# Two recurrent stages on one core: one weight split, one wait and some filler tiles placed anew, and a second accumulator bank

### What is the reference?

```python
# block 1: the RWKV recurrence, two heads of 64 to a turn, 8 turns (x and h are 256 x 2048)
proj = rms_norm(x) @ w_in                       # the columns of turn i+1 are computed within turn i
state = state * w_t + sa[..., None] * b_t + v_t[..., None] * k_t
y = state @ r_t                                 # done by chunks of 128 tokens with a triangular inverse
x = x + concat(y_dsa, y_rwkv) @ w_out           # the share of turn i-1 is added within turn i

# block 2: the gated delta rule, two value heads to a turn, 8 turns, and windowed attention
proj = rmsnorm(h) @ w_in
sol = triangular_solve(a_strict, rhs)           # u, w
v_new = u - w @ state
o = (q * exp(g)) @ state + qk @ v_new
state = state * exp(g_last) + (k * exp(g_last - g)).T @ v_new
h = h + concat(y_a, y_b) @ w_out
```

### Which lines change?

In the RWKV turns VectorE's first low split of a turn (`feed1(0)`) comes ahead of the token shift and the mix and no longer behind them. TensorE's wait for `s_y` comes behind `feed1(8)` and no longer ahead of it. Two tiles of half 9 move from before the second chunk's update to behind its right-hand side, and two tiles of half 11 move ahead of the wait for y. In the delta turns pair 5 (halves 10 and 11) gathers in `pm[:, 4]` and is counted by a semaphore of its own, and two tiles of half 13 move ahead of the wait for the state.

```diff
--- before.py
+++ after.py
@@ -207,7 +207,7 @@
         EV_AB = plus(EV_T1, 6 * RWKV_P - 6, 4 * RWKV_P, 0)
         EV_DN0 = plus(EV_AB, 1, 0, 0)
         EV_T2 = plus(EV_DN0, 2, 2, 2)
-        EV_SC = plus(EV_T2, 11 * DN_H - 5, 6 * DN_H, DN_H - 1)
+        EV_SC = plus(EV_T2, 10 * DN_H - 5, 6 * DN_H, DN_H - 1)
         EV_SOUT = plus(EV_SC, 32, 32, 32)
         Y_T1, Y_T2, Y_SC = 1, 17, 33
         SUMMED = [8, 8, 5, 12, 15]
@@ -345,6 +345,18 @@
 
         (q_b, q_c, q_cu, q_z, q_a), _ = areas(0, [(3, S), (3, S), (3, S + 2), (3, S), (3, S)])
 
+        def bank2(j):
+
+            return gp[:, 2, :] if j == 10 else pm[:, 4, :] if j == 5 else gp[:, 0, :]
+
+        def copied(j):
+
+            return s_evac[2] if j == 10 else sem("s_dn_copied") if j == 5 else s_evac[0]
+
+        def copies(j, i):
+
+            return EV_T2[2] + i if j == 10 else i if j == 5 else EV_T2[0] + 10 * i + j - (j > 5) - (j > 10)
+
         def fed(j):
             if j < 6:
                 return w_raw[:, j, :] if j < 4 else w_v0 if j == 4 else w_z
@@ -487,8 +499,7 @@
             def added(j, i):
                 if (i, "F", 2 * j + 1) not in T2_AT:
                     return
-                bank = 2 if j == 10 else 0
-                pool.wait_ge(s_evac[bank], EV_T2[2] + i + 1 if bank else EV_T2[0] + 11 * i + min(j + 1, 11))
+                pool.wait_ge(copied(j), copies(j, i) + 1)
                 G.tensor_tensor(fed(j), head[:, 0:S], head[:, S:2 * S], ALU.add).then_inc(sem("s_fed"), 1)
 
             def turn2(i, last=False):
@@ -851,15 +862,17 @@
                                        start=c == 0, stop=True)
                     ins.then_inc(sem("s_rw_mrhs"), 1)
                     if c == 0:
+                        feed1(8, p, last)
                         pe.wait_ge(s_y, Y_T1 + 2 * p + 1)
-                        feed1(8, p, last)
+                    else:
+                        feed1(9, p, last, (6, SUB))
                     pe.wait_ge(sem("s_rw_rhs"), NT * p + c + 1)
                     for hd in range(2):
                         o = slice(c * P + 64 * hd, c * P + 64 * hd + 64)
                         ins = T.matmul(pm[:, 4, o], r_Y[:, 2 * hd + c, :], r_rhs[:, c, 64 * hd:64 * hd + 64], start=True,
                                        stop=True)
                     ins.then_inc(sem("s_rw_mU"), 1)
-                    feed1(9 + c, p, last)
+                    feed1(9 + c, p, last, (0, (6, SUB)[c]))
                     pe.wait_ge(sem("s_rw_U"), NT * p + c + 1)
                     if c == 0:
                         T.matmul(pm[:, 0, 0:P], r_tok[:, 2, :], r_U[:, 0, :], start=True, stop=False)
@@ -873,11 +886,12 @@
                         T.matmul(pm[:, 1, o], r_R[:, hd, c, :], r_U[:, c, v], start=c == 0, stop=False)
                         ins = T.matmul(pm[:, 1, o], r_R[:, hd, 2 + c, :], r_tok[:, c, v], start=False, stop=True)
                 ins.then_inc(sem("s_rw_my"), 1)
+                feed1(11, p, last, (0, 2))
                 pe.wait_ge(sem("s_rw_yt"), p + 1)
                 if last:
                     pe.wait_ge(s_evac[1], EV_T1[1] + 4 * (p - 1) + 4)
                 transposes([(pm[:, 2, c * P:(c + 1) * P], r_X[:, c, :]) for c in range(NT)], sem("s_rw_yT"))
-                feed1(11, p, last)
+                feed1(11, p, last, (2, SUB))
                 pe.wait_ge(sem("s_rw_yTo"), p + 1)
                 T.matmul(pm[:, 3, 0:S], con("heads"), r_X[:, 2:4, :].rearrange("p a b -> p (a b)"), start=True, stop=True)
                 T.matmul(pm[:, 3, S:2 * S], con("heads"), r_D[:, 2, :], start=True, stop=True).then_inc(sem("s_rw_mean"), 1)
@@ -1198,14 +1212,11 @@
                 if (i, "F", n) not in T2_AT:
                     return
                 j, first = n // 2, n % 2 == 0
-                bank = 2 if j == 10 else 0
                 if first and tiles[0] == 0:
-                    if bank:
+                    if j == 10:
                         pe.wait_ge(s_evac[1], EV_T2[1] + 6 * i)
-                        pe.wait_ge(s_evac[2], EV_T2[2] + i)
-                    else:
-                        pe.wait_ge(s_evac[0], EV_T2[0] + 11 * i + min(j, 10))
-                wide_half(gp[:, bank, :], T2_AT[i, "F", n], 0, 0, h_both, [SUB * (n % 2) + t for t in range(SUB)],
+                    pe.wait_ge(copied(j), copies(j, i))
+                wide_half(bank2(j), T2_AT[i, "F", n], 0, 0, h_both, [SUB * (n % 2) + t for t in range(SUB)],
                      [first and t == 0 for t in range(SUB)], [not first and t == SUB - 1 for t in range(SUB)], tiles)
 
             def fold2(i, w, bank, tiles=(0, SUB)):
@@ -1280,11 +1291,12 @@
                 ins.then_inc(sem("s_dn_mS"), 1)
                 for v in range(2):
                     T.matmul(pm[:, 2, v * P:(v + 1) * P], n_QK[:, 2 * v, :], n_vn[:, v, :], start=True, stop=True)
+                feed2(13, i, (0, 2))
                 pe.wait_ge(sem("s_dn_S"), i + 1)
                 state = n_S.rearrange("p a b -> p (a b)")
                 T.matmul(pm[:, 3, 0:S], n_qkv[:, 1, P:S], state, start=True, stop=True)
                 T.matmul(pm[:, 3, S:2 * S], n_qkv[:, 0, P:S], state, start=True, stop=True).then_inc(sem("s_dn_mks"), 1)
-                feed2(13, i)
+                feed2(13, i, (2, SUB))
                 pe.wait_ge(sem("s_dn_r1"), i + 1)
                 for v in range(2):
                     ins = T.matmul(pm[:, 0, S + v * P:S + (v + 1) * P], n_Y[:, 2 * v + 1, :], n_r1[:, v, :], start=True,
@@ -1817,8 +1829,7 @@
                 act.wait_ge(s_sub, T2_AT[i, "F", 2 * j + 1] + 1)
                 if i or j:
                     act.wait_ge(sem("s_fed"), 12 * i + j)
-                bank = 2 if j == 10 else 0
-                A.activation(head[:, 0:2 * S], gp[:, bank, :], ACT.Copy).then_inc(s_evac[bank], 1)
+                A.activation(head[:, 0:2 * S], bank2(j), ACT.Copy).then_inc(copied(j), 1)
 
             def feed2(n, i, kind="F"):
                 if (i, kind, n) in T2_AT:
@@ -2228,6 +2239,7 @@
                 slot(6)
 
             def rwkv(p, last=False):
+                feed1(0, p, last)
                 for j in range(3):
                     dve.wait_ge(s_evac[j], EV_T1[j] + (6 * p - 3 if j == 0 and p else 0))
                 link(V.tensor_tensor(r_D, r_raw[:, :, 0:S], r_raw[:, :, 1:S + 1], ALU.subtract))
@@ -2240,7 +2252,6 @@
                 V.tensor_tensor(r_sq, kk, kk, ALU.mult).then_inc(sem("s_rw_kk2"), 1)
                 if last:
                     folded1(p - 1, 3, gp[:, 1:3, :])
-                feed1(0, p, last)
                 feed1(1, p, last)
                 fold1(p, 0)
```

### What does the profiler show before the change?

The page is one execution under the profiler, slowest core; times in us unless marked ns, Lnnn a source line. Parts: engine busy times, 40 slices in busy tenths (PEclk is TensorE's granted clock), DMA queues, the critical chain, the costliest instruction groups (busy, mean ns, idle before and its releaser), DMA issues.

```text
span 3063.4 us, 51263 instructions
## 1 busy us (share of the span) xinstructions
PE 2938.2 (96%) x19159; PEld 2598.2 (85%) x19159; DVE 2091.8 (68%) x3111; ACT 1580.6 (52%) x2255; POOL 163.6 (5%) x203
## 2 busy tenths in 40 slices
PE   6999999999999999999899999999996999999998
PEld 6988888887998888777788888888886888888887
DVE  5666666666478789898666776776675666666655
ACT  5444444443366656777545545554553554545543
POOL 0000000001000000000011111110111000000000
PEclk9999999999999999999999999999998999999999
DMA  5423333321589989999344444444442555555554
GB/s 203 152 94 122 121 124 120 119 91 52 164 261 290 287 277 327 342 349 356 117 136 142 158 147 150 147 159 144 143 155 82 162 183 196 187 191 187 190 190 138
DMA packets 232524, 547.96 MB, mean 179 GB/s; under 512 B 17296, under 2 KB 99472, under 8 KB 232336
## 3 DMA queue, kind: packets, MB, share of 16 engines
q1 hardware_dynamic: 230256, 539.54, 53.5%
q0 software_dynamic: 1936, 5.64, 0.8%
q10 hardware_dynamic: 144, 0.19, 0.0%
HBM read 540.05 MB, written 2.10 MB: 177 GB/s over the span
## 4 chain that ended last, share of the span: by engine, by line
PE 67%; issue 24%; DVE 5%; ACT 2%; POOL 0%; POOLq 0%; DVEq 0%; ACTq 0%
PE gp L552 25%; PE gp L554 13%; PE gp L539 6%; PE gp L540 6%; PE gp L541 6%; PE pm L655 3%; PE pm L643 1%; DVE w_lo L1996 1%; PE pm L632 1%; ACT w_hi L1399 1%; ACT head L1821 0%; DVE arena L2024 0%; PE pm L1318 0%; POOL arena L447 0%; PE pm L658 0%
## 5 line engine op out<-in xcount | busy, mean ns | idle before, releaser
L1996 DVE TENSOR_TENSOR w_lo<-stage,w_hi 128x1024 fp32r<-128x1024 f32 x944 | 1149.9, 1226 | 512.0 <-ACT w_hi L1399 497.4
L1399 ACT ACTIVATE w_hi<-stage 128x1024 fp32r<-128x1024 f32 x944 | 993.7, 1057 | 689.1 <-PE gp L554 338.0
L552 PE MATMUL gp<-h_both,w_hi 128*128 128x512 f32 x2976 | 1062.8, 400 | 8.2 <-ACT head L1821 4.2
L554 PE MATMUL gp<-h_both,w_lo 128*128 128x256 f32 x2976 | 828.2, 278 | 0.0
L552 PEld LDWEIGHTS gp<-h_both,w_hi 128*128 128x128 f32 x2976 | 558.5, 188 | 138.9 <-ACT head L1821 10.1
L554 PEld LDWEIGHTS gp<-h_both,w_lo 128*128 128x128 f32 x2976 | 560.4, 188 | 0.4
L539 PE MATMUL gp<-h_both,w_hi 128*128 128x256 f32 x1216 | 364.3, 300 | 20.3 <-DVE h_both L2008 7.2
L540 PE MATMUL gp<-h_both,w_hi 128*128 128x256 f32 x1216 | 345.5, 284 | 0.0
L541 PE MATMUL gp<-h_both,w_lo 128*128 128x256 f32 x1216 | 345.3, 284 | 0.0
L539 PEld LDWEIGHTS gp<-h_both,w_hi 128*128 128x128 f32 x1216 | 234.4, 193 | 31.4 <-DVE h_both L2008 8.5
L540 PEld LDWEIGHTS gp<-h_both,w_hi 128*128 128x128 f32 x1216 | 234.7, 193 | 2.1 <-issue 1.7
(11 more groups left out here) (552 smaller groups left out, 4855.1 us busy)
## 6 DMA issues: line engine op xcount, KB each, us to landing
stage<-in_stream SPq DMA_DIRECT2D x1017, 512.0 KB, 4.5
x<-in_x SPq DMA_DIRECT2D x4, 512.0 KB, 6.4
arena<-c POOLq DMA_DIRECT2D x16, 128.0 KB, 2.3
out<-arena SPq DMA_DIRECT2D x4, 512.0 KB, 2.6
arena<-in_lora POOLq DMA_DIRECT2D x8, 192.0 KB, 2.8
arena<-arena POOLq DMA_DIRECT2D x16, 64.0 KB, 2.5
c<-in_c POOLq DMA_DIRECT2D x1, 896.0 KB, 4.8
c<-in_c SPq DMA_DIRECT2D x1, 704.0 KB, 13.4
```

The costliest lines, as they stand in the source:

```text
L552: T.matmul(bank.rearrange("p (a b) -> p a b", a=2), w_hi[:, slot, w], both[:, :, kts[t], :], start=first[t], stop=False)
L554: ins = T.matmul(bank[:, 0:S], w_lo[:, slot, w], both[:, 0, kts[t], :], start=False, stop=last[t])
L1399: A.activation(w_hi[:, slot, :], stage[:, k, :], ACT.Copy).then_inc(s_hi, 1)
L1996: V.tensor_tensor(w_lo[:, slot, :], stage[:, sub % SLOTS, :], w_hi[:, slot, :].bitcast(F32), ALU.subtract).then_inc(s_lo, 1)
```

### What were the times without the change?

| | |
|---|---|
| time, median of 3 runs | 3075.34 us (3062.26 to 3076.12) |
| profiled execution | 3065.2 us, span 3063.4 us |
| TensorE matmul busy | 2938.2 us (96%) |
| VectorE busy | 2091.8 us (68%) |
| ScalarE busy | 1580.6 us (52%) |
| GpSimd busy | 163.6 us (5%) |
| share of the chain that ended last | PE 67%, issue 24%, DVE 5%, ACT 2% |
| one low split, L1996 | 1226 ns mean, 944 of them |
| one high split, L1399 | 1057 ns mean, 944 of them |
| one copy to `head`, L1821 | 596 ns mean, 90 of them |

### What did the forecast say?

TensorE was taken to bound both stages. 12 us from the RWKV turns and 5 us from the delta turns sum to 17 us, some 0.55%, off a median of 3075.3: predicted 3059 us, range 3045 to 3074.

### What happened to the run time?

New time over old: 0.9917, so faster.

The changed kernel takes 3047.11 us, the median of 6 runs (3036.76 to 3054.36), against 3075.73 us before (6 runs, 3062.26 to 3077.95). The ratio over all runs is 0.9917, with a 95% interval of 0.9887 to 0.9946: 25.5 us less, between 17 and 35. The runs of each kernel fall into two groups about 12 us apart, two of the six before but three of the six after in the quicker one; group against group, as sorted by eye, the means differ by 23.2 and 23.7 us, so part of the 28.6 us between the two medians is which group they fell into.

The account below looks back on a forecast made before the run.

Parts of the forecast that it names:

- The change takes no matmul away and wins only the waits between them: Both stages: with TensorE busy 68.1 of 70 us (RWKV) and 99.5 of 100 us (delta), only short waits can be won.
- Moving the split forward ends the wait of the turn's first fold: RWKV turns: the split makes the low part the first fold takes; TensorE waits for it 4.9 us in 5 turns.
- Half 8 covers the wait for y: RWKV turns: half 8, now run ahead of the wait for y, should cover its 4.7 us in 7 turns.
- Two tiles ahead of each of two links cover the links' waits: RWKV turns, L632 (3.3 us) and L859 (2.9 us): each single wait, at most 0.5 us, is shorter than two tiles.
- Those four waits are 15.8 us: RWKV turns: the waits at first fold, y, L632 and L859 total 15.8 us; 12 counted, some returning at the next split.
- The gain was reckoned at full clock: Both stages: TensorE was taken to be busy at full clock; no size was given for clock loss.
- A second bank for pair 5 wins perhaps half of the 10.1 us for the copy: Delta turns: freeing the pairs on both sides wins perhaps half of 10.1 us in 25 weight-load waits, 5 us.
- the two tiles of half 13 most of 1.8 us: Delta turns, L1285: tiles put ahead may win most of its 1.8 us; with the bank, 5 us counted in all.
- It ends slower if VectorE, held up by ScalarE's high part: RWKV key norm: late token mix stalls TensorE, 19 us in 8 turns against 12 won, about 3083 us; slower 0.05.

### Why was the prediction right in its direction and short in its size?

The main cause: TensorE bounds both stages, and the change takes short stalls out of its stream, 3.0 us of every middle RWKV turn of 75.0 us and 1.0 us of every middle delta turn of 106.9 us. With the RWKV edits alone the kernel took 0.9946 of the time before, with the delta edits alone 0.9978, with all 0.9917, 25.5 us less. The prediction gave 17 us less and 3059 us (3075.3 less 17 is 3058.3), with 3045 to 3074 us as its range; 3047.11 us lies near the lower end. That it lies so low is in part chance: the two medians are 28.6 us apart, while the two stages measured alone won 16.6 and 6.8 us, 23.4 us together.

- *The change takes no matmul away and wins only the waits between them.* Right. The matmul count is 19159 in both profiles, and in a window of 70 us in the middle RWKV turns its matmuls went from 68.11 to 69.55 us busy.
- *Moving the split forward ends the wait of the turn's first fold.* Right. With the split alone put back a middle turn took 73.2 us and not 72.0 us, and the wait for the low part was there again, 1.0 us at the matmul and 1.2 us at the weight load.
- *Half 8 covers the wait for y.* Right: with the wait put back ahead of it the turn took 0.88 us more.
- *Two tiles ahead of each of two links cover the links' waits.* Right: with these tiles put back the turn took 0.95 us more.
- *Those four waits are 15.8 us, of which 12 us count, since TensorE comes earlier to the next split and some comes back there.* Here the step failed, in size. With the RWKV edits alone the kernel took 16.6 us less, and in the profiled execution of the changed kernel the stretch from the first to the last key norm was 18.7 us shorter. Two things were wrong. First, the four waits were priced at the matmuls, 0.98 + 0.67 + 0.48 + 0.37 = 2.5 us in a middle turn. The weight loads of the same places waited 1.2 + 0.8 + 0.6 + 0.5 = 3.1 us, as the kernel before shows (290 to 505 us, three turns; the last two lines have two waits, as the third falls outside; the first line also holds six waits of 0.2 to 0.3 us that the change leaves):

```profile
PEld gp L539 <- issue: 5.2, 9, 1.2
PEld gp L539 <- DVE y_both L2008: 2.4, 3, 0.8
PEld pm L632 <- ACT arena L1594: 1.2, 2, 0.6
PEld pm L859 <- ACT arena L1585: 1.0, 2, 0.5
```

The turn became 3.0 us shorter. Second, 3.8 us were taken off because some would come back at the next split, and nothing did: the edits put back one by one cost 1.20, 0.88 and 0.95 us, together 3.03 us. What came back was 0.2 us a turn elsewhere, where the first tile of half 10 now waits for ScalarE's copy of the pair before it. The profile's end of a matmul is modelled and lies behind the start of its successor: in these turns a filler matmul is recorded with 283 ns, and the next starts 120 ns after it. So the idle time before the next matmul is shorter than what the stream lost. The Trainium skill, TensorE: Matmul & The Clock Gate, in "Step-by-step: what each phase is for", says that weight loads are pulled ahead so that the next tile's weights load while the present matmul runs. The trace agrees: in 70 us of the changed kernel's middle RWKV turns weight loads are busy for 65.48 us and matmuls for 69.55 us. At each of the four places the weight load shows the longer wait, and the weight loads' sum came nearer to what the turn lost.
- *The gain was reckoned at full clock.* In part not so in the first and the last turn. In the changed kernel they took 69.6 us each, with a granted clock of 0.66 over 160 to 165 us and 0.91 over 640 to 660 us. With the RWKV edits alone they took 68.4 and 68.1 us at a clock of 1.00 in both stretches, and the seven turns were 21.4 us shorter than before and not 18.7 us. The kernel before lost some clock in its last turn too (0.91 over 660 to 680 us), so part of the 21.4 us is clock.
- *A second bank for pair 5 wins perhaps half of the 10.1 us for the copy, the two tiles of half 13 most of 1.8 us, 5 us in all.* The mechanism was right and the size short: the stage became 7.1 us shorter. With pair 5 back in the common bank it was 5.3 us longer than in the changed kernel, with the tiles back 2.2 us. The waits for the copy fell by more than half, from 10.1 us to 2.4 us, but the inverse then waited 2.9 us more for ScalarE, which the prediction did not name. The two tiles were worth more than their row, 0.34 us a turn against waits of 0.22 us; why is open.
- *It ends slower if VectorE, held up by ScalarE's high part, hands on the mix so late that TensorE stalls at the key norm.* This happened in one turn of eight, and not by ScalarE. In turn 0 the wait went from 0.85 us to 1.98 us; with the split put back it was 0.85 us again. VectorE did not wait for a high part there: the split itself, 1.22 us, ran ahead of the mix and delayed it. The other turns have no wait there, probably because two halves and a fold run ahead of their key norm; in turn 0 the fold is missing. Turn 0 gained nothing from the moved split: the next key norm began at 229.2 us both with the split back and with the RWKV edits alone, at a granted clock of 1.00.

### What carries over to other kernels?

On an engine that is 97% busy, list the waits of its weight loads turn by turn beside those of its matmuls: the former (3.1 us of waits that went, 0.2 us that came) gave the 3.0 us that a turn lost to 0.2 us, the latter (2.5 us) were a sixth short. Here stalls at different links of the engine that bounds its stage could be added without a discount. Two tiles of filler (0.36 us each in the RWKV turns) covered a wait of 0.5 or 0.6 us; look then at what the tiles delay where they were taken from. Where whole runs scatter by 15 us, measure an edit by the length of a repeated turn, and keep an untouched stage as the control.

### What did the runs show of the hardware?

The part behind the delta turns is the same code in all eight profiled executions, yet it took one of two lengths: 753.6 us before, 753.0 us with VectorE's split put back and 752.3 us with the wait for y put back, and 764.5 to 766.0 us in the other five (the changed kernel, the moved tiles put back, pair 5 back in the common bank, and the edits of either stage alone). The windows of 2500 to 2600 us show the difference as pace and not as waits. First the kernel before, then the changed one:

```profile
2500.00:2600.00 100.00, 100.00 (x579) 87.44 (x578) 62.44 (x84) 50.97 (x67) 0.00 (x0) 1.00 0.58 191
```
```profile
2500.00:2600.00 100.00, 100.00 (x568) 86.77 (x567) 61.31 (x82) 51.39 (x68) 0.00 (x0) 1.00 0.58 188
```

TensorE is busy throughout at a granted clock of 1.00 in both, and starts 579 or 568 matmuls in 100 us, 1.9% apart. The length did not go with the edits: it was long with the tiles back and short with the wait back. This is why the profiled pair of executions differ by 10.8 us where the medians differ by 28.6 us, and a likely reason, not shown, why the runs of one kernel fall into two groups about 12 us apart, such as 3062.26 and 3064.90 us beside 3075.34 to 3077.95 us before. What sets the pace was not tried.

After a stall of 2 us the granted clock fell in some executions and not in others. Five of the profiled kernels have the moved split, and in each TensorE waited 1.98 or 1.99 us at the key norm of turn 0. In three the clock then fell (the changed kernel, the wait for y put back, pair 5 back in the common bank); in two it stayed at 1.00 (the moved tiles put back, the RWKV edits alone). In the changed kernel it was 0.66 over 160 to 165 us, an average over the levels of 1.2 and 2.4 GHz, and the 16 matmuls that follow the key norm took 3.61 us. With the RWKV edits alone the 16 matmuls took 2.26 us. First the changed kernel, then the RWKV edits alone:

```profile
160.00:165.00 5.00, 4.19 (x20) 4.02 (x21) 4.76 (x12) 2.48 (x6) 0.00 (x0) 0.66 0.48 158
```
```profile
160.00:165.00 5.00, 4.09 (x30) 3.84 (x31) 4.82 (x12) 2.57 (x6) 0.00 (x0) 1.00 0.47 154
```

The first turn took 69.6 us and 68.4 us in these two. The Trainium skill, TensorE: Matmul & The Clock Gate, says in "What's actually happening", of a kernel's start, that the number of slow matmuls of one kernel is "run-variable". At this place in the middle of a kernel the traces show the like: the same 16 matmuls, in stretches with the same code, took 3.61 us and 2.26 us.
